# Attention steps of a quarter tile behind its twelve weight matmuls instead of among them

### What is the reference?

```python
q, k, v, g = _split(h @ w_in, [ATT_Q, ATT_KV, ATT_KV, ATT_Q])      # 2048 x 5120 weights
q = q.reshape(bsz, L, ATT_HEADS, HEAD_DIM) * (HEAD_DIM ** -0.5)
...
# prompt: causal softmax attention over one block of 256 tokens
# samples: mean key of each of 8 past blocks of 256 tokens gates the block
gate = jnp.einsum('bkgqd,bknd->bkgqn', qg, kmean)
gval, gidx = lax.top_k(gate, ksel)                                  # 3 of 8 blocks
o = _moba_attend(qg, k_own, v_own, bias_own, k_sel, v_sel, bias_sel)
...
return (o.reshape(bsz, L, ATT_Q) * jax.nn.silu(g)) @ w_out
```

### What does the change do?

`weave` issues the 12 weight matmuls of a quarter first and then all its attention steps. The nine exponentials of a unit are issued in two parts, five in one quarter and four in the next. ScalarE's copy of a weight tile's high part moves from the third quarter of a tile (ahead of the steps) to its fourth (behind them); VectorE's subtraction moves from the fourth quarter to the second of the next tile. For the last six value steps, one of the two sets of value pages is loaded through SyncE's queue instead of GpSimd's, with semaphores of its own, and the store of the value rows is issued later.

```diff
--- before.py
+++ after.py
@@ -1627,13 +1627,10 @@
 
 def weave(pe, parts, steps, run):
 
-    count = 12 // (len(steps) + 1)
+    for _ in range(12):
+        next(parts, None)
     for step in steps:
-        for _ in range(count):
-            next(parts)
         run(pe, step)
-    for _ in range(12 - count * len(steps)):
-        next(parts, None)
 
 
 class Cross:
@@ -2054,10 +2051,10 @@
 
     SEMS = ["tables_in", "table_in", "spilled", "xt_in", "rows_stored", "step", "tanh", "gated", "q_out",
             "turned", "turn_out", "scores", "own_scores", "biased", "own_biased", "biases", "exped", "recips", "v_used", "o_ready", "o_rows",
-            "p_scores", "p_biased", "p_max", "p_exped", "p_recip", "p_probs", "g_hi", "g_lo", "gs_gated", "swish"]
+            "p_scores", "p_biased", "p_max", "p_exped", "p_recip", "p_probs", "g_hi", "g_lo", "gs_gated", "swish", "v_late0", "v_late1"]
     BASE0, PERIOD = 40, 12
     SC, TN, MI, PR = 2, (3, 4, 5), 6, 7
-    TAIL, CHUNKS = 14, 5
+    TAIL, CHUNKS, SHARED = 14, 5, 26
 
     def __init__(self, e, p_in, p_out, res_in, res):
         self.e, self.p, self.po, self.rin, self.res = e, p_in, p_out, res_in, res
@@ -2159,17 +2156,25 @@
 
         eng.wait_ge(self.s["turned"], self.fill[key, f] + 1)
 
+    def landed(self, kind, Q, bi):
+
+        c = 2 * Q + bi
+        if kind == "v" and bi and Q >= self.SHARED:
+            return self.s[f"v_late{Q % 2}"], 64 * ((Q - self.SHARED) // 2 + 1)
+        n = c // 4 + 1
+        return (self.k_in if kind == "k" else self.v_in)[c % 4], 64 * n
+
     def page(self, eng, kind, Q, bi, free):
 
         e, U, q = self.e, Q // 4, Q % 4
         hp, b, c = U // 4, 2 * (U % 4) + bi, 2 * Q + bi
         src = e.d[f"cache_{kind}"][0].rearrange("n t h c -> n t (h c)")
-        dst, sem = (self.kring, self.k_in) if kind == "k" else (self.vring, self.v_in)
+        dst, sem = self.kring if kind == "k" else self.vring, self.landed(kind, Q, bi)[0]
         for g in range(4):
             page = eng.value_load(self.table[0:1, ds(b * NPG + 4 * q + g, 1)], min_val=0, max_val=src.shape[0] - 1)
             if g == 0 and free:
                 eng.wait_ge(*free)
-            eng.dma_start(dst[c % 4][:, g:g + 1, :], src[ds(page, 1), :, 256 * hp:256 * hp + 256].rearrange("n t c -> t n c")).then_inc(sem[c % 4], 16)
+            eng.dma_start(dst[c % 4][:, g:g + 1, :], src[ds(page, 1), :, 256 * hp:256 * hp + 256].rearrange("n t c -> t n c")).then_inc(sem, 16)
 
     def sync(self, sp):
         e, s, d = self.e, self.s, self.e.d
@@ -2187,6 +2192,9 @@
                 if qr == self.BASE0 + 3 * Q + 1:
                     for bi in range(2):
                         self.page(sp, "k", Q + 2, bi, (s["turned"], self.fill[("K", Q, bi), 1] + 1))
+            for Q in range(self.SHARED, 32):
+                if qr == self.BASE0 + 3 * Q + 14:
+                    self.page(sp, "v", Q, 1, (s["v_used"], Q - 1))
         for n in range(m + len(self.order) - 1 + RAW, min(m + len(self.order) + self.po.slots + RAW, len(e.src))):
             e.load(sp, n)
 
@@ -2211,11 +2219,11 @@
             if Q == 2:
                 store_keys(2)
                 store_keys(3)
-            if Q == 18:
+            if Q == 31:
                 self.out_of(pool, ("rows", self.order.index(23), 0))
                 pool.dma_start(d["v_prompt_o"][0, 0].rearrange("(t p) h c -> p t (h c)", p=128), self.vrows[:, 0:2, :]).then_inc(s["rows_stored"], 16)
                 pool.dma_start(d["v_sample_o"][0].rearrange("b t h c -> (b t) (h c)"), self.vrows[0:TSA, 2, :]).then_inc(s["rows_stored"], 16)
-            for bi in range(2):
+            for bi in range(2 if Q < self.SHARED else 1):
                 self.page(pool, "v", Q, bi, (s["v_used"], Q - 1) if Q >= 2 else None)
         self.out_of(pool, ("OT", 7, 0))
         pool.wait_ge(s["p_probs"], AH)
@@ -2243,7 +2251,7 @@
         if kind == "K":
             Q, bi = U, a
             c = 2 * Q + bi
-            pe.wait_ge(self.k_in[c % 4], 64 * (c // 4 + 1))
+            pe.wait_ge(*self.landed("k", Q, bi))
             for hi in range(2):
                 bank = self.turn_bank(pe, step, hi)
                 for g in range(4):
@@ -2286,8 +2294,7 @@
             if a < 4:
                 Q = 4 * U + a
                 for bi in range(2):
-                    c = 2 * Q + bi
-                    pe.wait_ge(self.v_in[c % 4], 64 * (c // 4 + 1))
+                    pe.wait_ge(*self.landed("v", Q, bi))
                 for g in range(4):
                     for j in range(4):
                         bi, hi = divmod(j, 2)
@@ -2382,11 +2389,11 @@
         if kind == "pO":
             f(self.qt[:, U, 0:TP], bank()[:, 0:TP], ACT.Copy).then_inc(s["turn_out"], 1)
 
-    def exps(self, act, U):
+    def exps(self, act, U, blocks):
 
         s = self.s
         act.wait_ge(s["biases"], U + 1)
-        for k in (NBLK, *range(NBLK)):
+        for k in blocks:
             x = self.pp[(4 * U + k // 2) % self.CHUNKS][:, BLK * (k % 2):BLK * (k % 2) + BLK] if k < NBLK else self.pp_own[:]
             self.e.nc.scalar.activation(x, x, ACT.Exp, bias=self.bias[:, k:k + 1], accum_out=self.den[:, k:k + 1]).then_inc(s["exped"], 1)
 
@@ -2628,16 +2635,18 @@
                             res_in.norm_scalar(act)
                         for h in b.head(j):
                             b.prompt_exps(act, h)
-                    if qi == 2:
-                        e.high(act, m + j + AHEAD)
                     if qr == 48:
                         act.wait_ge(b.s["spilled"], 16)
                     for step in b.steps(qr):
                         b.scalar(act, step)
                     for U in b.rel(qr, 13):
-                        b.exps(act, U)
+                        b.exps(act, U, (NBLK, 0, 1, 2, 3))
+                    for U in b.rel(qr, 14):
+                        b.exps(act, U, (4, 5, 6, 7))
                     if qi == 1 and j > 24:
                         b.gate_scalar(act, j - 25)
+                    if qi == 3:
+                        e.high(act, m + j + AHEAD)
                     if qi == 3 and j >= 35:
                         for h in range(3 * (j - 35), min(3 * (j - 34), 14)):
                             b.split_scalar(act, h)
@@ -2663,6 +2672,8 @@
                             res_in.norm_vector(dve)
                         if j:
                             b.evacuate(dve, j - 1)
+                    if qi == 1 and j:
+                        e.low(dve, m + j - 1 + AHEAD)
                     for U in b.rel(qr, 1):
                         b.gather(dve, U)
                     for U in b.rel(qr, 30):
@@ -2680,7 +2691,6 @@
                     for U in b.rel(qr, 11):
                         b.biases(dve, U)
                     if qi == 3:
-                        e.low(dve, m + j + AHEAD)
                         if j > 24:
                             b.gate_vector(dve, j - 25)
                         if j >= 36:
@@ -2688,6 +2698,7 @@
                                 b.split_vector(dve, h, h + 1)
             for j in range(KC + 1):
                 if j == 0:
+                    e.low(dve, m + n - 1 + AHEAD)
                     b.evacuate(dve, n - 1)
                     b.samples_vector(dve)
                     b.split_vector(dve, 12, 13)
```

### What does the profiler show before the change?

How to read it: one execution, slowest core, us unless ns; L and a number is a source line. 1 busy time by engine, 2 the same in 40 slices (tenths; PEclk the granted TensorE clock), 3 DMA queues, 4 the chain that set the end, 5 groups by cost and what they waited for, 6 DMA issues and landing times. The chain is left out here.

```text
span 2141.7 us, 40252 instructions
## 1 busy us (share of the span) xinstructions
PE 2056.6 (96%) x15826; PEld 1946.7 (91%) x15826; DVE 1158.8 (54%) x1840; ACT 940.3 (44%) x1533; POOL 222.0 (10%) x386
## 2 busy tenths in 40 slices
PE   6999999999999999999999999899999999899996
PEld 6899999999999999999999997798888878799976
DVE  5647766556465565466545544635554555545445
ACT  6545445334244342345433344425554555433442
POOL 1000000010100101000100000010233334200000
PEclk9999999999999999999999999999999999999998
DMA  8486555564655646655555574586788877655741
GB/s 239 130 243 165 150 140 133 136 171 124 172 143 148 172 124 163 194 146 147 149 147 152 145 235 138 163 236 179 216 256 256 263 237 223 213 143 157 223 151 50
DMA packets 537229, 373.29 MB, mean 174 GB/s; under 512 B 14907, under 2 KB 506616, under 8 KB 536170
## 3 DMA queue, kind: packets, MB, share of 16 engines
q1 hardware_dynamic: 516210, 303.38, 51.2%
q0 software_dynamic: 20832, 67.34, 10.0%
HBM read 349.48 MB, written 21.19 MB: 173 GB/s over the span
## 5 line engine op out<-in xcount | busy, mean ns | idle before, releaser
L123 ACT ACTIVATE w_high<-w_raw 128x2048 fp32r<-128x2048 f32 x232 | 443.4, 1911 | 663.5 <-PE bank L172 605.0
L128 DVE TENSOR_TENSOR w_low<-w_raw,w_high 128x2048 fp32r<-128x2048 f32 x232 | 531.3, 2290 | 300.6 <-ACT w_high L123 300.5
L167 PE MATMUL bank<-x_hi,w_high 128*128 128x320 f32 x1664 | 496.2, 313 | 0.0
L167 PE MATMUL bank<-x_lo,w_high 128*128 128x320 f32 x1664 | 490.6, 310 | 0.0
L167 PEld LDWEIGHTS bank<-x_hi,w_high 128*128 128x128 f32 x1664 | 313.3, 188 | 1.1
L167 PEld LDWEIGHTS bank<-x_lo,w_high 128*128 128x128 f32 x1664 | 313.4, 188 | 0.2
L172 PE MATMUL bank<-x_hi,w_low 128*128 128x320 f32 x1664 | 260.9, 309 | 0.0
L172 PEld LDWEIGHTS bank<-x_hi,w_low 128*128 128x128 f32 x1664 | 248.3, 188 | 0.0
L167 PE MATMUL bank<-xo_x_hi,w_high 128*128 128x320 f32 x640 | 206.9, 334 | 8.4 <-PEq L105 8.4
L167 PE MATMUL bank<-xo_x_lo,w_high 128*128 128x320 f32 x640 | 197.4, 319 | 0.0
L2172 POOL DMA_DIRECT2D value_pages<-in_cache_v x256 | 137.8, 538 | 222.1 <-issue 148.4
(11 more groups left out here) (429 smaller groups left out, 3474.1 us busy)
## 6 DMA issues: line engine op xcount, KB each, us to landing
w_raw<-in_ev_w_in SPq DMA_DIRECT2D x104, 1024.0 KB, 5.8
w_raw<-in_od_w_in SPq DMA_DIRECT2D x40, 1024.0 KB, 6.5
w_raw<-in_ev_w_out SPq DMA_DIRECT2D x32, 1024.0 KB, 6.0
value_pages<-in_cache_v POOLq DMA_DIRECT2D x256, 128.0 KB, 3.3
key_pages<-in_cache_k SPq DMA_DIRECT2D x256, 128.0 KB, 3.0
w_raw<-in_ca_w_kv SPq DMA_DIRECT2D x16, 1024.0 KB, 6.9
w_raw<-in_ca_w_q SPq DMA_DIRECT2D x16, 1024.0 KB, 5.8
w_raw<-in_od_w_out SPq DMA_DIRECT2D x16, 1024.0 KB, 5.9
```

The source lines that it names most:

```text
L123: self.nc.scalar.activation(self.w_high[n % HI][:], self.w_raw[n % RAW][:], ACT.Copy).then_inc(self.w_hi, 1)
L128: self.nc.vector.tensor_tensor(self.w_low[n % RAW][:], self.w_raw[n % RAW][:], self.w_high[n % HI][:].bitcast(F32), ALU.subtract).then_inc ...
L167: e.nc.tensor.matmul(out, hi[:, k, cols], rhs(k)[part], start=(k == 0 and part == 0), stop=False)
```

### What were the times without the change?

| | before |
|---|---|
| median of 3 runs | 2142.26 us (2141.7 to 2146.09) |
| profiled execution, its own time | 2143.32 us |
| its span | 2141.7 us |
| mean granted TensorE clock | 0.984 of full speed |
| TensorE matmul busy | 2056.6 us (96%) |
| VectorE busy | 1158.8 us (54%) |
| ScalarE busy | 940.3 us (44%) |
| TensorE busy from 1450 to 1500 us (attention stage) | 47.32 of 50 us |
| TensorE busy from 1600 to 1650 us (attention stage) | 48.79 of 50 us |
| DMA share in that last stretch | 0.90, 268 GB/s |

### What happened to the run time?

The kernel now needs 1.2% less time.

The changed kernel takes 2116.66 us (median of 4 runs, 2114.77 to 2118.32) against 2142.45 us before (median of 4, 2141.7 to 2146.09), a ratio of 0.9876 with a 95% interval of 0.9859 to 0.9893. That is 25.8 us less, more than twice the 11 us forecast. The profiled execution took 2118.32 us, its span is 2116.7 us.

The account below looks back on a forecast made before the run. The prediction took TensorE to bound the attention layer and summed 2142 - 8 (waits for ScalarE) - 7 (switches) + 4 (waits from standing together) to about 2131 us, with 2119 to 2143 us for 8 in 10.

Parts of the forecast that it names:

- Waits for ScalarE: TensorE's key transposes wait 9.7 us for ScalarE to free a bank; most of this expected gone, about 8 us gained.
- Switches: Each return from transposes to weight matmuls costs about 0.08 us; 143 fewer returns, up to 11 us, taken as 7 us gained.
- The waits from standing together: A quarter's fourth key fill waits 0.1 us or more for a bank ScalarE empties; 4 us lost over 32 quarters.
- the way to the other side: Fills and exponentials queue on ScalarE, every key quarter stalls 0.7 us, 22 us in all, ending at 2149 us; slower 0.09.
- Value loads "add nothing": Value loads moved to SyncE for six steps have slack of more than half a tile and add nothing.

### Why was the prediction right in direction and wrong in size?

**The main cause of the measured outcome** is the new place of one instruction in ScalarE's list: the 1.91 us copy of the next weight tile, moved from ahead of the attention steps in the third quarter to behind those of the fourth. With it put back (and VectorE's subtraction with it) the kernel took 2136.03 us instead of 2116.66, so that some 18 to 19 us hang on it. TensorE's key transposes then waited 18.6 us for ScalarE in place of 5.0, and 10.2 us of the attention layer's input projection ran at 1.2 GHz, at most 5.1 us of work. The second cause is the value loads: with all of them back on GpSimd's queue the kernel took 2125.68 us, 8 to 9 us more. The place of the steps, the change's main idea, gave next to nothing: alone on the kernel before it took 2143.98 us against 2145.0 (ratio 0.9996, interval 0.9986 to 1.0005), and with it alone taken out of the change the time was 2118.72 us (ratio 0.9884, interval 0.9867 to 0.9902), in whose interval the whole change's ratio of 0.9876 lies. Put on one after the other, each measured against the kernel before, the three parts lead from 1 to 0.9996 (the place of the steps), to 0.9915 (ScalarE's and VectorE's order) and to 0.9876 (the value loads).

**Waits for ScalarE, forecast at 8 us gained: the mechanism was right, the term was too small.** The prediction named exponentials and weight copy together and counted the 9.7 us of five listed waits in a stretch that ended at 1760 us. Over the whole projection there were 12.1 us of waits before key transposes, and with the steps left apart and the rest of the change none remained. With the steps together on ScalarE's old order they were 19.6 us. The split of the exponentials, which the prediction credited too, does nothing once the weight copy is out of the way: with them in one piece the kernel took 2116.16 us.

**The clock: missing from the sum.** Three stretches of 3.4 us at half speed followed waits in the projection before, none after; about 5.1 us came from there in the two profiled executions.

**Switches, forecast at 7 us from 0.08 us per return: the step that misread a row.** Behind a transpose group the next weight matmul starts 0.03 us after the last transpose and the one after it 0.23 us later. The prediction took the 0.23 against 0.15 as a cost, but the two distances together (0.26 us) are just one transpose (0.109) and one weight matmul (0.147). Returns from 128-row transposes are free. Groups on 32-row quadrants do have a switch: they begin 0.24 us behind the last weight matmul instead of 0.15. With waits and half-speed stretches taken out, the distances between TensorE's starts in the projection sum to 467.0 us with the steps among the weight matmuls and 463.1 us with the steps together: 3.9 us.

**The waits from standing together, forecast at 4 us lost over 32 quarters: the size was right, the distribution was not.** The prediction had the fourth of four neighbouring groups of key transposes wait a little in every such quarter. It cost 4.7 us (6.0 us of excess distances before key transposes instead of 1.3 with the steps apart), in six quarters of 0.9 to 1.1 us, where exponentials of a prompt head or the copy of value rows stand ahead of the copies. That ate the 3.9 us of the switches: the projection took 473.5 us with the steps together and 473.3 us apart. On the old ScalarE order, standing together made key transposes wait 7.5 us longer, which is the way to the other side that the prediction named; it undid the gain of that part alone and was outweighed by the rest.

**Value loads "add nothing": the step that failed outright.** The prediction took it that all loads had slack. GpSimd starts a page every 1.15 us, eight pages are 9.2 us, and the last six value steps follow each other at 6.9 to 8.2 us. Before, this cost waits of 4.5 us, at 1838 and 1855 us and so outside the stretch that the prediction read; with the rest of the change it cost 6.9 us and a half-speed stretch of 6.8 us.

**Left out: the two cross-attention layers**, which use the same routine to place their steps. Their query projections took 88.3 us each before and 85.7 us after, while the pause that follows grew from 4.2 to 5.5 us in both: a gain of about 1.2 us each. The two spans differ by 25.0 us: the projection's 23.8 us and 1.2 us behind it, where the second of these layers stands. Measured by the distances between TensorE's starts, all waits of the projection went from 22.6 to 7.9 us; these 14.7 us, the 5.1 of clock and the 3.9 of switches make up its 23.8 us. Ahead of it the two executions are level: in the changed kernel's the first cross-attention layer began 1.7 us later, behind a longer opening with the same instructions, and that was made up by the start of the projection.

Still open: the share of VectorE's subtraction, which was put back only together with the weight copy. Waits for VectorE's evacuation (1.4 us with both early, 0.3 us with both late) are the part of the 19 us that may be its own. Open too are what ScalarE's order gives alone with the steps apart and the loads as before, which no kernel measured, and how much of each part's gain is the clock's.

### What carries over to other kernels?

An engine that is half idle can still stop the busiest one: look at what stands in its in-order list just ahead of the small instruction that frees a buffer, and put long work that nobody needs soon behind it. When several edits are made together, the one in the title need not be the one that pays; undo them one at a time. Read waits over the whole stage, to its last step, and cost an alternation between two kinds of matmul from the sum over the whole group, never from a single start-to-start distance.

### What did the runs show of the hardware that was not expected?

- In the kernel before, the three half-speed stretches of 3.4 us followed waits of 2.1, 2.9 and 3.4 us; with the value pages on one queue one of 6.8 us followed a wait of 4.7 us. So a pause of 2.1 us can be followed by a stretch that costs some 1.7 us on top. It need not be: another of 2.1 us (at 1684 us) was followed by none, and with only the place of the steps changed three waits of 2.4, 2.5 and 2.9 us were followed by none either, one of 3.5 us by a stretch of 3.4 us.
- Full fp32 transposes and the weight matmuls around them follow without a loss at the change: 0.109 us and 0.147 us apart, and a change from one to the other adds nothing to their sum (eight transposes and a weight matmul: 1.02 us).
- Starting a DMA whose address comes from a table takes about 1.15 us on GpSimd's queue (0.54 us busy and 0.61 us in which nothing shows) and about 1.1 us on SyncE's (starts at 1805.56, 1806.66 and 1807.80 us).
